# Branch-A sums in two alternating homes, bias products over two steps, and keys placed by DMA in an eight-core encoder kernel

## The diff under test

- The running sums `acc` have two homes, in chunks 3 and 2 of X, by turns of head pairs. The flush of late work at the first copy of a pair is gone. Queries of branch B lie in chunk 3 too, so one flush stands in the dense work of the last pair, before the first of them is written.
- P tiles come in three pairs of neighbours. VectorE multiplies two steps by the bias in one operation, after the second step's exp. Values follow four steps behind, not three. This holds for branches A and B.
- Normalised keys of both heads are written by one VectorE operation to a staging tile `kst`, and two DMAs on SP carry the two halves of partitions to their buffers. Before, two VectorE operations of 64 partitions wrote them.
- In the dense work of each pair the four key units come before the query units.
- The values of branch B are copied by one operation, not two.

```diff
@@ -222,6 +222,7 @@
         sqb = [sb(f"sq{i}", [128, 512], BF16) for i in range(4)]
+        kst = [sb(f"kst{i}", [128, 512], BF16) for i in range(4)]
         cst_b = sb("cst_b", [128, 256], BF16)
@@ -254,7 +255,7 @@
         vst = [Xb(i // 2, 14336 + (i % 2) * 1024, 1024, BF16) for i in range(4)]
-        acc = [Xb(2, u * 8192, 8192, F32) for u in range(2)]
+        accs = [[Xb(3 - pb, u * 8192, 8192, F32) for u in range(2)] for pb in range(2)]
         ob = [Xb(2, i * 2048, 2048, F32) for i in range(8)]
@@ -275,13 +276,15 @@
         P = [YP[:, 8192 + i * 512:8192 + (i + 1) * 512] for i in range(6)]
+        PP = [YP[:, 8192 + i * 1024:8192 + (i + 1) * 1024] for i in range(3)]
         Erev = [YP[:, 0:3072], YP[:, 3072:6144], YP[:, 6144:8192], Gv(27136, 8192, BF16)]
...
         K_X01 = [[("q", b, n) for n in range(NTC)] + [("k", b, n) for n in range(NTC)] + [("kp", b), ("vst", 2 * b), ("vst", 2 * b + 1)] for b in range(2)]
-        K_X2 = [("acc", u, Q) for u in range(2) for Q in range(4)] + [("ob", i) for i in range(8)]
-        K_X3 = [("qb", b) for b in range(16)]
+        K_ACC = [[("acc", pb, u, Q) for u in range(2) for Q in range(4)] for pb in range(2)]
+        K_X2 = K_ACC[1] + [("ob", i) for i in range(8)]
+        K_X3 = K_ACC[0] + [("qb", b) for b in range(16)]
         VT = [("vt1", q) for q in range(5)] + [("vt2", j) for j in range(5)] + ["vt3"]
...
@@ -484,7 +487,12 @@
                      reads=[("scr", ri)], writes=[("scr", ri)])
-                for rows, out, tr, rk, wk in dst:
+                if split:
+                    ki = rot("kst", range(4))
+                    dst_ = [(ALLP, kst[ki][:, :], False, [], [("kst", ki)])]
+                else:
+                    dst_ = dst
+                for rows, out, tr, rk, wk in dst_:
                     i0, i1 = psb[bk][rows, :], scr[ri][rows, :]
@@ -492,6 +500,11 @@
                         reads=[("ps", bk), ("scr", ri)] + rk + VD, writes=wk)
+                if split:
+                    outs, wk = split(n)
+                    for rows, out in outs:
+                        S.dma("sp", lambda e, rows=rows, out=out: e.dma_start(out=out, in_=kst[ki][rows, :]), ("kstc", ki),
+                              reads=[("kst", ki)], writes=wk)
             return [(0.216, mm(k)) for k in range(8)], (0.216, fin)
@@ -499,8 +512,8 @@
 
-        def k_dst(buf, n):
-            return [(rows, kbuf[buf][u][rows, 256 + n * 512:256 + (n + 1) * 512], False, [], [("k", buf, n)]) for u, rows in ((0, U0), (1, U1))]
+        def k_split(buf):
+            return lambda n: ([(rows, kbuf[buf][u][rows, 256 + n * 512:256 + (n + 1) * 512]) for u, rows in ((0, U0), (1, U1))], [("k", buf, n)])
 
...
@@ -555,9 +568,8 @@
         def kb_unit(l, n, banks, stat):
-            return qk_unit(l, ("KVB", l), 0, 256, n, 27,
-                           [(U0, kb[0][U0, n * 512:(n + 1) * 512], False, [], [("kb", n)]),
-                            (U1, kb[1][U1, n * 512:(n + 1) * 512], False, [], [("kb", n)])], banks, stat)
+            return qk_unit(l, ("KVB", l), 0, 256, n, 27, [], banks, stat,
+                           lambda n: ([(U0, kb[0][U0, n * 512:(n + 1) * 512]), (U1, kb[1][U1, n * 512:(n + 1) * 512])], [("kb", n)]))
 
@@ -578,9 +590,8 @@
                 src = psb[bk][:, :].rearrange("p (t f) -> p t f", f=128)
-                S.op("dve", lambda e: e.tensor_copy(out=vb[:, 4 * tq:4 * tq + 4, 0:64], in_=src[:, :, 0:64]),
-                     reads=[("ps", bk)], writes=["vb"])
-                S.op("dve", lambda e: e.tensor_copy(out=vb[:, 4 * tq:4 * tq + 4, 128:192], in_=src[:, :, 64:128]),
+                S.op("dve", lambda e: e.tensor_copy(out=ap(vb, 4 * tq * 192, [[192, 4], [128, 2], [1, 64]]),
+                                                    in_=src.rearrange("p t (g f) -> p t g f", g=2)),
                      reads=[("ps", bk)], writes=["vb"])
@@ -634,7 +645,9 @@
                     bk = rot("S", SB)
-                    ps = rot("P", range(6))
+                    if i % 2 == 0:
+                        pj = rot("P", range(3))
+                    ps = 2 * pj + i % 2
                     slots[i] = ps
@@ -643,10 +656,14 @@
                          reads=[("ps", bk)], writes=[("P", ps)])
-                    a, b, ev = st["ev"]
-                    pv = P[ps][:, :].rearrange("p (a b) -> p a b", a=a)
-                    S.op("dve", lambda e: e.tensor_tensor(out=pv, in0=pv, in1=ev, op=ALU.mult),
-                         reads=[("P", ps), ("E", st["e"])], writes=[("P", ps)])
+                    if i % 2 == 1:
+                        o0, dims = steps[i - 1]["ev"]
+                        o1, dims1 = st["ev"]
+                        assert dims == dims1 and steps[i - 1]["e"] == st["e"]
+                        ev = ap(Ebuf[:, :, :], o0, [[o1 - o0, 2]] + dims)
+                        pv = PP[pj].rearrange("p (g a b) -> p g a b", g=2, a=dims[0][1])
+                        S.op("dve", lambda e: e.tensor_tensor(out=pv, in0=pv, in1=ev, op=ALU.mult),
+                             reads=[("P", ps - 1), ("P", ps), ("E", st["e"])], writes=[("P", ps - 1), ("P", ps)])
                     now[0] = i
...
@@ -700,15 +718,13 @@
                     def post(ob_, u=u, r0=r0):
-                        if u == 0 and r0 == 0:
-                            late_flush()
                         av = ap(acc[u], r0 * 32, [[32, 4], [512, 4], [1, 32]])
...
                         S.op("dve", lambda e: e.tensor_copy(out=av, in_=iv),
-                             reads=[("ps", ob_)], writes=[("acc", u, Q) for Q in range(4)])
+                             reads=[("ps", ob_)], writes=[("acc", pb, u, Q) for Q in range(4)])
                         if u == 1 and r0 == 12:
                             fin_hook("p3")
-                    steps.append(dict(qk=qk, pv=pv, ev=(4, 128, e_rep(h, 512, 128, 4)), e=2, group={"post": post}, last=True))
+                    steps.append(dict(qk=qk, pv=pv, ev=e_rep(h, 512, 128, 4), e=2, group={"post": post}, last=True))
 
...
@@ -784,7 +800,7 @@
                                         in1=Dn[di][rows, :].rearrange("p (r s) -> p s r", r=16), op=ALU.mult),
-                                        reads=[("acc", uu, Q), ("D", di)], writes=[("ya", Q)])
+                                        reads=[("acc", pb, uu, Q), ("D", di)], writes=[("ya", Q)])
                             late_add(6, fin)
...
@@ -1132,23 +1148,25 @@
             segs = []
-            u1_ = []
-            for n in range(NTC):
-                u1_ += [q_unit(l, ("A", l, 1), 0, 512, 1, n, dbank, sbank), k_unit(l, ("A", l, 1), 128, 512, 1, n, dbank, sbank)]
+            u1_ = [k_unit(l, ("A", l, 1), 128, 512, 1, n, dbank, sbank) for n in range(NTC)]
+            u1_ += [q_unit(l, ("A", l, 1), 0, 512, 1, n, dbank, sbank) for n in range(NTC)]
             vu = [v_unit(l, ("A", l, 1), 1, tp, dbank) for tp in range(8)]
...
             for c in (2, 3):
-                s_ = []
+                s_ = [k_unit(l, ("A2", l), 256 + (c - 2) * 128, 512, c, n, dbank, sbank) for n in range(NTC)]
                 for n in range(NTC):
-                    s_ += [q_unit(l, ("A2", l), (c - 2) * 128, 512, c, n, dbank, sbank),
-                           k_unit(l, ("A2", l), 256 + (c - 2) * 128, 512, c, n, dbank, sbank)]
+                    s_.append(q_unit(l, ("A2", l), (c - 2) * 128, 512, c, n, dbank, sbank))
                     s_.append(kq[(c - 2) * 4 + n])
...
                 segs.append(weave(s_) + fin_)
-            segs.append(weave([qbu[(cc, n)] for n in (0, 1) for cc in range(4)]))
+            def free_acc():
+                late_flush()
+                S.alias(K_X3, K_ACC[0])
+            w3 = weave([qbu[(cc, n)] for n in (0, 1) for cc in range(4)])
+            segs.append(w3[:8] + [(0.0, free_acc)] + w3[8:])
             fill = Fill()
@@ -1169,7 +1187,7 @@
                 steps += ps_
-            run_steps(steps, fill, 3)
+            run_steps(steps, fill, 4)
             fill.drain()
@@ -1190,7 +1208,7 @@
             q_merge = sum(c_ for c_, _ in merge0) / 41.0
-            look = 3
+            look = 4
 
```

More of the change, by code:

```diff
@@ L455, in norm_b, with qk_unit @@
                     reads=[("x", c, n), ("scr", ri)] + VD, writes=[("h", c, n)])
-        def qk_unit(l, key, wcol, width, n, gcol, dst, banks, stat):
+        def qk_unit(l, key, wcol, width, n, gcol, dst, banks, stat, split=None):
             st = {}
@@ L524, in k_unit @@
         def k_unit(l, key, wcol, width, c, n, banks, stat):
-            return qk_unit(l, key, wcol, width, n, 25, k_dst(c % 2, n), banks, stat)
+            return qk_unit(l, key, wcol, width, n, 25, [], banks, stat, k_split(c % 2))
         def v_unit(l, key, vh, tp, banks):
@@ L675, in e_rep @@
         def e_rep(h, off, width, rep):
-            return Ebuf[:, h, off:off + width].unsqueeze(1).broadcast_to([128, rep, width])
+            return h * EW + off, [[0, rep], [1, width]]
         def pair_steps(l, c, fin_hook):
             buf = c % 2
```

(15 more changed lines are left out.)

## The program it belongs to

```python
for l in range(2):
    h = rmsnorm(x, norm_mix_g[l])
    qa, ka, va, qb, kb, vb, ga, gb = split(h @ w_in[l])        # 8 heads of 64 in A; 8 query, 2 kv heads in B
    qa, ka, qb, kb = per-head rmsnorm of each
    # branch A: three dilated windows (128,1), (512,4), (2048,16), bias per relative position,
    # the three outputs weighted by their softmax denominators
    ya = dilated_mixer(qa, ka, va, biases_a)
    # branch B: +-128 tokens, a learned sink logit per head
    yb = banded_attention(qb, kb, vb, bias_b, 128, 128, sink=sink_b[l])
    x = x + (sigmoid(ga) * (ya @ w_branch_a[l]) + sigmoid(gb) * (yb @ w_branch_b[l])) @ w_out[l]
    h = rmsnorm(x, norm_ffn_g[l])
    x = x + (silu(h @ w_ffn_gate[l]) * (h @ w_ffn_up[l])) @ w_ffn_down[l]
    h = rmsnorm(x, norm_ple_g[l])
    x = x + sigmoid(h @ w_ple_gate[l]) * (p[l] @ w_ple_proj[l])
```

## Where the time went without the edit

| | before |
|---|---|
| time, median of 3 (lowest to highest) | 2270.4 us (2269.32 to 2271.53) |
| the profiled execution's own time | 2271.84 us |
| its span on the slowest core; all cores | 2270.1 us; 2263.1 to 2270.1 |
| PE, PEld, DVE, ACT busy | 2076.3, 1028.6, 1184.3, 947.1 us |
| chain that ended last, by engine | PE 77%, ACT 8%, issue 6%, DVE 5%, DMA 3% |

### Profiler output for the unedited kernel

How to read it: one execution, slowest core, us unless ns; L and a number is a source line. 1 busy time by engine, 2 the same in 40 slices (tenths; PEclk the granted TensorE clock), 3 DMA queues, 4 the chain that set the end, 5 groups by cost and what they waited for, 6 DMA issues and landing times.

```text
span 2270.1 us, 33019 instructions; the slowest of 8 cores (2263.1 to 2270.1 us)
## 1 busy us (share of the span) xinstructions
PE 2076.3 (91%) x11080; PEld 1028.6 (45%) x11296; DVE 1184.3 (52%) x1947; ACT 947.1 (42%) x1527; POOL 186.8 (8%) x201
## 2 busy tenths in 40 slices
PE   5877879899999999999988777898999999999998
PEld 1555534344444444444446554343444444444443
DVE  3788878565421221126856888775555122211376
ACT  4677786544311001113656778754433110011132
POOL 4110000010100000000130100000000000000000
PEclk9999999999999999999999999999999999999999
DMA  9641423575645304431253414344736622062113
GB/s 232 108 59 28 74 38 38 93 104 82 94 52 65 38 1 50 68 38 28 98 102 74 52 29 68 56 71 58 127 42 93 86 31 38 1 83 34 24 35 138
DMA packets 233790, 149.20 MB, mean 66 GB/s; under 512 B 87515, under 2 KB 211579, under 8 KB 233595
## 3 DMA queue, kind: packets, MB, share of 16 engines
q0 software_dynamic: 152240, 85.01, 30.5%
q1 hardware_dynamic: 81388, 62.08, 9.3%
HBM read 211.07 MB, written 21.00 MB: 102 GB/s over the span
## 4 chain that ended last, share of the span: by engine, by line
PE 77%; ACT 8%; issue 6%; DVE 5%; DMA 3%; ACTq 0%; DVEq 0%; POOL 0%; another core or an unknown queue 0%; SPq 0%; POOLq 0%
PE ps L116 63%; PE ps L113 15%; ACT YP L113 2%; DVE X L113 2%; ACT G L113 2%; ACT scr L113 2%; DMA ring<-w_in 1%; DVE hT L113 1%; DVE YP L113 1%; ACT sq L113 1%; ACT L113 1%; DMA ring<-w_out 1%; DVE scr L113 0%; ACT hT L113 0%; DMA vscr<-X 0%
## 5 line engine op out<-in xcount | busy, mean ns | idle before, releaser
L116 PE MATMUL ps<-hT,ring 128*128 128x512 bf16 x4392 | 1096.0, 383 | 23.0 <-DMA ring<-w_in 8.2
L116 PEld LDWEIGHTS ps<-hT,ring 128*128 128x128 bf16 x4536 | 443.3, 99 | 513.6 <-issue 36.2
L113 ACT ACTIVATE scr<-ps 128x512 f32<-128x512 f32 x480 | 274.5, 595 | 891.4 <-PE ps L113 844.7
L113 ACT ACTIVATE YP<-ps 128x512 bf16<-128x512 f32 x504 | 291.5, 592 | 189.6 <-PE ps L113 174.1
L113 DVE TENSOR_TENSOR G<-ps,scr 128x512 bf16<-128x512 f32 x176 | 113.3, 685 | 465.4 <-PE ps L113 459.8
L116 PE MATMUL ps<-G,YP 128*128 128x512 bf16 x1256 | 295.6, 379 | 1.4
L113 DVE TENSOR_TENSOR YP<-YP,Ebuf 128x512 bf16<-128x512 bf16 x504 | 202.7, 420 | 85.2 <-ACT YP L113 81.6
L113 DVE TENSOR_TENSOR X<-ps,X 128x512 f32<-128x512 f32 x192 | 131.2, 688 | 179.7 <-PE ps L113 175.4
L113 PE MATMUL ps<-hT,ring 128*128 128x512 bf16 x634 | 213.4, 380 | 1.0
L116 PEld LDWEIGHTS ps<-G,YP 128*128 128x128 bf16 x1280 | 125.2, 98 | 151.0
L116 PE MATMUL ps<-YP,G 128*128 128x128 bf16 (+2 forms) x864 | 128.4, 247 | 59.2 <-DVE X L113 36.4
(11 more groups left out here) (82 smaller groups left out, 1788.9 us busy)
## 6 DMA issues: line engine op xcount, KB each, us to landing
ring<-w_in POOLq DMA_DIRECT2D x42, 512.0 KB, 9.8
X<-x SPq DMA_DIRECT2D x16, 1024.0 KB, 14.8
YP<-w_ffn_down POOLq DMA_DIRECT2D x8, 1408.0 KB, 18.4
ring<-w_ffn_gate POOLq DMA_DIRECT2D x20, 512.0 KB, 8.6
ring<-w_ffn_up POOLq DMA_DIRECT2D x20, 512.0 KB, 10.4
ring<-w_out POOLq DMA_DIRECT2D x8, 1024.0 KB, 10.9
xscr<-X SPq DMA_DIRECT2D x8, 1024.0 KB, 4.1
X<-xscr SPq DMA_DIRECT2D x8, 1024.0 KB, 10.8
```

The lines of the kernel that those rows point to most:

```text
L113: self.prog[eng].append(lambda e, c=call, s=s: getattr(e, c[0])(*c[1], **c[2]).then_inc(s, 1))
L116: self.prog[eng].append(lambda e, c=call: getattr(e, c[0])(*c[1], **c[2]))
```

## On the chip

New time over old: 0.9882, so faster.

| | before | changed |
|---|---|---|
| time, median (lowest to highest) | 2270.95 us (2269.32 to 2271.53) | 2243.98 us (2242.22 to 2245.18) |
| the profiled execution's own time; its span | 2271.84; 2270.1 us | 2242.86; 2241.3 us |
| VectorE (DVE) busy in the span | 1184.3 us | 1126.8 us |

The ratio is 0.9882, 95% interval 0.9865 to 0.9899: 27 us, or 1.2%, faster. The forecast was 2249 us with a range of 2233 to 2265.

A forecast was written before the change was run, and what follows sets the result against it. No single engine was taken to bind attention; in-order queues waiting on each other set the time, TensorE's longest waits naming VectorE. 2 x (9 + 3) = 24 us less, 21 kept: 2249 us, 8 in 10 between 2233 and 2265.

The forecast's parts named there:

- the joint products: Branch A of a layer: one bias product for two steps, 147 products become 74, saving 10.5 us of VectorE work.
- the keys: Branch A of a layer: keys scaled in one operation, not two of 748 ns, 12 times, saving 9 us VectorE work.
- the flush: Three pair boundaries a layer: late logarithms and divisions ahead of the copy TensorE waits for, about 1 us per boundary.
- one rate for all VectorE work: Branch A of a layer: about 20 of 167 us VectorE work saved, about half counted as time, 9 us a layer.
- the half: Attention: about half of saved VectorE work counts, 9 us a layer, because ScalarE's work stays and becomes the next limit.
- The keys' DMA latency: Key copies by DMA: they gain latency but are issued early in the pair before; no time was put on it.
- The way to the other side: Joint product, later and longer, holds TensorE on every pair of steps: 0.1 us on 160 pairs, 2286 us; slower chance 0.07.

## Afterwards

### Why the prediction was right, and where its sum was wrong

**The time.** 2244 us lies in the range, 5 us from the forecast of 2249. The direction and the place, branch A, were right. The sum behind it was right by errors that cancel, so its closeness is in part luck: of 24 us it gave, by its own shares, about 10 to the joint products, 8 to the keys and 6 to the flush. Put back one at a time, they cost 2.3, 16 and 9.5 us.

**The main cause.** The gain comes from the keys: one VectorE operation and two DMAs, issued early, in place of two operations of VectorE. With keys written by VectorE again and query and key units alternating as before, and all else kept, the kernel took 2266.4 us: 20 of the 27 us are gone. What the second operation cost was its place. VectorE's queue runs in order; a key operation first waits for ScalarE, and behind it stand the copies that free the two output banks. With keys by VectorE and the key units still first, a pair of half-partition operations of 1.60 us stood ahead of such a copy, and TensorE waited 2.19 us; at the same place of the changed kernel one operation of 0.75 us stood there, and the wait was 1.40 us. Over branch A of both layers TensorE waited 38.0 us for these copies and adds in the kernel before, 28.0 us in the changed one and 38.6 us with keys by VectorE, key units first. Scaling each key twice into the staging tile, with nothing else changed, brought the waits back too (39.6 us), though the keys still travelled by DMA. It cost 22 us for 28 us of VectorE work; in its trace about 15 us of the loss lie in branch A and 8 us before it, where the first keys of a layer land later.

**The clock's share.** Less waiting is only about half of the gain. On the cores whose matmul records are complete, TensorE's idle time fell from 176.4 to 161.0 us, and its busy time, for the same 11296 matmuls, from 2089.8 to 2076.4 us; the granted clock averaged 0.981 before and 0.988 after. The prediction had no term for this.

**The failed step: one rate for all VectorE work.** The prediction counted bias products and keys alike, about half of what VectorE saves. The sizes were right: a joint product saves 153 ns where 144 were estimated (from casts that read PSUM, another operation), a key operation 750 ns, and VectorE's busy time in branch A of layer 1 fell by 17.6 us where about 20 were counted. The Trainium skill, "VectorE: DVE Perf Modes", section "The TRN2 errata — SBUF-src ops pay a fixed extra latency per instruction", says that the extra latency is paid once per instruction and larger tiles spread it; the 687 ns beside twice 420 agree. But the value of the two differs. Going back to one product for each step, with values still four steps behind, added 22 us of VectorE time and 2.3 us to the kernel, which is within the uncertainty of 5 us. With keys written by VectorE again, key units still first, VectorE had 34 us more and the kernel took 16 us longer (2261.9 us). Products have slack: the values they feed follow four steps later, and with single products TensorE's waits for them did not grow. The key operations stand in front of a copy that TensorE needs at once. The reason given for the half, that ScalarE becomes the next limit, is borne out only in part: ScalarE is now the busier of the two, and TensorE's waits for its exponentials in branch A of both layers rose from 15.2 to 19.2 us, but those for VectorE's copies are still longer (28.0 us).

**The keys' DMA latency.** The prediction put it at nothing, because the copies are issued early in the pair before. That holds only through the order of the units. With query and key units alternating again and keys by DMA, the kernel took 2275.0 us. At one start of a pair the last key was scaled about 1 us before TensorE was ready for it, its DMA took 6.9 us beside two weight loads, and TensorE waited 7.7 us; over the span of the slowest core it waited 29.1 us for keys. The Trainium skill, "DMA: Bandwidth & Descriptors", section "Rules for kernel authors", has the rule to issue early and wait late; this run shows its price. The Trainium skill, same page, section "Anatomy of one DMA — SWDGE (gpsimd) path", puts the fixed cost of a DMA issued from GpSimd near 2 us. The key DMAs are issued on SP, and their median of 2.1 us is close to that; the 6.9 us beside other traffic is what a plan has to allow for.

**The flush.** The flush of late work at the first copy of a pair was forecast to cost about 1 us at each of six boundaries; putting it back cost 9.5 us. The waits did not sum to more: TensorE was idle for 161.7 us with it and 161.0 us without. Its matmuls took longer, 2087.9 against 2076.4 us. At the boundary that was looked at, two waits of 1.40 and 1.86 us became one of 3.33 us, after which the granted clock was 0.50 for 4 us, against 1.00 without the flush. The term was right in sign, but left the clock out.

**The way to the other side.** The prediction said that the kernel ends slower if the joint product holds TensorE on every pair of steps. This was not seen: TensorE's waits for the products in branch A of both layers fell from 18.1 to 5.7 us. With one product for each step and values four steps behind they were 1.8 us. So the joint product by itself lengthens them, by some 4 us, and the fall points to the deeper look (values four steps behind, not three).

**What stays open.** Values four steps behind instead of three was not tried alone, so its worth in time is not shown; with the homes, the joint product and the single copy of values it is worth 6.6 us while keys are placed by VectorE. Effects do not simply add: the flush alone cost 9.5 us in the changed kernel. And of the 34 us won in branch A, about 9 are lost again behind branch B of layer 0; only one wait of 3.4 us there was found. That stretch was 704 us before and 710 us or more in every other run, so neither the flush, the joint product, the key DMA nor the order alone explains it.

### What to carry to other kernels

Price work on a shared in-order engine by what stands behind it in the queue, not by the engine's busy time: 22 us of VectorE time were worth about 2 us in one place, and 34 us were worth 16 in another (each within about 5 us). A copy moved to DMA takes its time out of that queue, but it pays only if its producer is placed early enough for the landing time under load; the order and the DMA have to be changed together. Several short stops of TensorE can be cheaper than one long stop of the same sum: with about the same 161 us of idle time, the kernel with the flush had 11.5 us more of matmul time.

### What the runs showed of the hardware

A VectorE operation of the key's kind took as long on 64 partitions (748 ns) as on 128 (750 ns). A bias product of 1024 elements took 687 ns, one of 512 took 420 ns. Two adjacent stops of TensorE of 1.40 and 1.86 us left the granted clock at 1.00; one of 3.33 us was followed by 4 us at 0.50. A 64 KB DMA between two SBUF tiles landed in 2.1 us as a rule, and in 6.9 us beside two loads of 512 KB on another queue, while the DMA engines were busy nine tenths of the time or more.
